# Four small lots instead of two for the compressed page cache, and cached pages of sample attention on one DMA queue

### What does this kernel compute?

```python
def nsa_sample(q, gates, cmp_new, slc_new, win_new, cache_cmp, cache_slc, cache_win, page_table,
               cmp_pe, w_cmp, rel_table):
...
    past_cmp = cache_cmp[page_table].reshape(b, npb, BLK, N_KV_HEADS, 2, ATT_HEAD_DIM)
    ckv = jnp.concatenate([compress_blocks(past_cmp, cmp_pe, w_cmp),
                           compress_blocks(jnp.pad(cmp_new, pad).reshape(new_shape), cmp_pe, w_cmp)], axis=1)
    kc, vc = ckv[..., 0, :], ckv[..., 1, :]
    pool = cache_slc.reshape((-1, bpp, BLK, N_KV_HEADS, 2, ATT_HEAD_DIM))
...
        from_pool = pool[phys, pidx % bpp, :, h_ix]
...
    o = nsa_query_block(q, pos, gates, kc, vc, fetch, wkv, wpos, rel_table)
```

### Which lines change?

Setup: the eight groups of pages are worked off in four lots of two groups. Lots 0 and 2 share one `set_out` buffer; lots 1 and 3 have one each, and lot 1's lies where tables and tokens of the setup lay. The tables move to the start of the arena, so the fourth group of pages is loaded only after the tokens and gains have been turned. VectorE sets out six groups in a row, with the additions of the norm between them, and then the last two. ScalarE's first rounding of the tokens waits for TensorE to have done lot 1 in place of all copies. Each product has 64 columns (65 in the last lot) instead of 128 (129), and there are twice as many.

Sample attention: all eight page loads of a sequence and the window load are issued by SyncE; before, ScalarE issued four of the eight for sequences 2 to 7.

```diff
-            LOTS, EIGHT = 2, 8
+            LOTS, EIGHT = 4, 8
             NCOL = N_KV * ALL_PAGES + 1
-            BY_LOT = N_KV * 4 * EIGHT
-            stage = at(0, 4 * 512 * EIGHT)
-            place = [512 * EIGHT * k for k in range(4)]
-            columns = [BY_LOT, BY_LOT + 1]
-            set_out = at(4 * 512 * EIGHT, 2, HD, BY_LOT + 1)
-            TABLES = 32896 - 12288
+            BY_LOT = N_KV * 2 * EIGHT
+            stage = at(0, 32896)
+            place = [12288, 16384, 28800, 8192]
+            columns = [BY_LOT] * (LOTS - 1) + [BY_LOT + 1]
+            set_out = [at(o, 2, HD, n) for o, n in zip((20608, 0, 20608, 12288), columns)]
...
-                    for u in range(8):
+                    for u in range(3):
+                        load_pages(sp, u, 0)
+                    sp.wait_ge(s_xt, 10)
+                    sp.wait_ge(s_g, 2)
+                    for u in range(3, 8):
                         load_pages(sp, u, 0)
...
-                    for u in range(4):
+                    for u in range(3):
                         load_pages(act, u, 4)
                     act.wait_ge(s_fr, 10)
...
                     act.wait_ge(s_xt, 10)
+                    act.wait_ge(s_g, 2)
+                    load_pages(act, 3, 4)
                     act.wait_ge(s_scr, 48)
                     for k in range(KD):
-                        if 2 <= k < 6:
-                            load_pages(act, k + 2, 4)
+                        if 3 <= k < 7:
+                            load_pages(act, k + 1, 4)
                         nrm.square(act, k)
...
-                    act.wait_ge(s_out_of, 16)
+                    act.wait_ge(mm[1], 2)
                     for k in range(KD):
                         act.activation(x.h[:, k, :], xT[:, k, :], ACT.Copy, scale=gain(k)).then_inc(s_xh, 1)
...
-                            pe.wait_ge(s_out_of, 12 + 4 * c if lot else 7 + c)
+                            pe.wait_ge(s_out_of, 4 * lot + 3 + c)
...
-                                                  set_out[r, c, d + odd, 0:n], start=(d == 0), stop=(d == HD - 2))
+                                                  set_out[lot][r, c, d + odd, :], start=(d == 0), stop=(d == HD - 2))
...
+                    def pages_set_out(u):
+                        lot, first = u // 2, 32 * (u % 2)
+                        dve.wait_ge(ld_p[u % 4], 16 * EIGHT * (u // 4 + 1))
+                        for c in range(2):
+                            if lot == 2:
+                                dve.wait_ge(mm[c], 1)
+                            dve.tensor_copy(set_out[lot][:, c, :, first:first + 32],
+                                            stage[:, place[u % 4]:place[u % 4] + 512 * EIGHT].rearrange("p (m c d) -> p c d m", m=32, c=2)[:, c, :, :]
+                                            ).then_inc(s_out_of, 1)
+
+                    for u in range(6):
+                        pages_set_out(u)
+                        if u < 5:
+                            nrm.add(dve, u + 1)
+                    for k in range(6, KD):
+                        nrm.add(dve, k)
                     dve.wait_ge(s_pe, 32)
-                    dve.tensor_copy(set_out[:, :, :, BY_LOT], pe_row.rearrange("p (c d) -> p c d", c=2)).then_inc(s_pe_set, 1)
-                    for u in range(4):
-                        dve.wait_ge(ld_p[u], 16 * EIGHT)
-                        for c in range(2):
-                            pages_set_out(u, c)
-                        if u < 3:
-                            nrm.add(dve, u + 1)
-                    for k in range(4, KD):
-                        nrm.add(dve, k)
-                    for c in range(2):
-                        dve.wait_ge(mm[c], 1)
-                        for u in range(4, 8):
-                            if c == 0:
-                                dve.wait_ge(ld_p[u % 4], 32 * EIGHT)
-                            pages_set_out(u, c)
+                    dve.wait_ge(s_out_of, 12)
+                    dve.tensor_copy(set_out[3][:, :, :, BY_LOT], pe_row.rearrange("p (c d) -> p c d", c=2)).then_inc(s_pe_set, 1)
+                    for u in range(6, 8):
+                        pages_set_out(u)
...
-                    load_cached(sp, 2, 0)
+                    load_cached(sp, 2)
...
-                            load_cached(sp, b + SLOTS, 0)
+                            load_cached(sp, b + SLOTS)
...
-                    act.wait_ge(S["qbd"], 1)
-                    load_cached(act, 2, 1)
                     keys(1)
...
-                        if b + 2 < DEC_BATCH:
-                            act.wait_ge(S["ov"], b)
-                            load_cached(act, b + 2, 1)
```

More of the change, by code:

```diff
@@ L276, in load_pages @@
                                   cache[bass.ds(page, 1), :, :].rearrange("a p n -> (a p) n")).then_inc(ld_p[u % 4], 16)
[L277 to L284, removed]
+            xnat = at(0, 5, D_MODEL)
+            hot = at(5120, LEN_R + LEN_F + LEN_W)
+            gnat = at(8400, 2, P)
+            tabl = at(8700, N_HEADS)
+            tab2 = part("su_tab2", 8720, 2, N_HEADS, dt=F32R)
+            hot_r, hot_w = part("su_hot_r", 8760, LEN_R, dt=F32R), part("su_hot_w", 8760 + LEN_R, LEN_W, dt=F32R)
+            hot_f = part("su_hot_f", 8760 + LEN_R + LEN_W, LEN_F + 8, dt=F32R)
+            assert place[0] >= 8760 + LEN_R + LEN_W + LEN_F + 8
             fr = norm_rows[:, :, :].rearrange("p a n -> p (a n)")
@@ L451, in _ @@
                         dve.tensor_scalar(gT[:, 8 * w:8 * w + 8], gT[:, 8 * w:8 * w + 8], 0.5, None, ALU.mult).then_inc(s_dch, 1)
[L453 to L457, removed]
@@ L1801, in build, with load_cached @@
         s_window = [sem(f"sa_window{k}", True) for k in range(SLOTS)]
-        def load_cached(sp, b, part=None):
-            half = PAGES // 2
-            for j in range(PAGES) if part is None else range(half * part, half * part + half):
+        def load_cached(sp, b):
+            for j in range(PAGES):
                 page = sp.value_load(page_sb[0:1, b * PAGES + j:b * PAGES + j + 1], min_val=0, max_val=N_POOL - 1)
@@ L1809, in load_cached @@
                              .rearrange("a p n -> (a p) n")).then_inc(s_pages[b % SLOTS], 16)
-            if part != 1:
-                sp.dma_start(pgw[b % SLOTS], io["cache_win_kv"][0, b, :].rearrange("(i p) h c d -> p i (h c d)", p=P)
-                             ).then_inc(s_window[b % SLOTS], 16)
+            sp.dma_start(pgw[b % SLOTS], io["cache_win_kv"][0, b, :].rearrange("(i p) h c d -> p i (h c d)", p=P)
+                         ).then_inc(s_window[b % SLOTS], 16)
         def attend_prompt():
```

### What does the profiler show before the change?

How to read it: one execution, slowest core, us unless ns; L and a number is a source line. 1 busy time by engine, 2 the same in 40 slices (tenths; PEclk the granted TensorE clock), 3 DMA queues, 4 the chain that set the end, 5 groups by cost and what they waited for, 6 DMA issues and landing times. The chain is left out here.

```text
span 1878.5 us, 39205 instructions
## 1 busy us (share of the span) xinstructions
PE 1695.3 (90%) x16443; PEld 1587.7 (85%) x16443; DVE 821.0 (44%) x1481; ACT 604.1 (32%) x964; POOL 100.0 (5%) x125
## 2 busy tenths in 40 slices
PE   3489999999979999999869898786997999999997
PEld 2479999999979999997756676456996999999996
DVE  4544344332243125745655665545426344343223
ACT  0132222221134212224337665335316222222122
POOL 0000000000000000101200001441000000000000
PEclk8789999999989999997879999898998999999998
DMA  9724444342211353312252002763311322323321
GB/s 290 252 59 148 150 137 148 112 114 83 87 50 58 84 117 80 78 49 67 66 145 56 26 20 70 243 212 110 95 57 45 88 80 78 88 79 92 91 77 50
DMA packets 260605, 189.34 MB, mean 101 GB/s; under 512 B 30020, under 2 KB 228160, under 8 KB 260323
## 3 DMA queue, kind: packets, MB, share of 16 engines
q1 hardware_dynamic: 247176, 167.13, 30.3%
q10 hardware_dynamic: 13308, 20.47, 3.5%
HBM read 176.14 MB, written 24.81 MB: 107 GB/s over the span
## 5 line engine op out<-in xcount | busy, mean ns | idle before, releaser
L519 PE MATMUL PS<-f_x_h,f_w_h 128*128 128x288 f32 x1408 | 305.4, 299 | 15.6 <-DVE f_w_l L843 8.0
L519 PE MATMUL PS<-f_x_h,f_w_l 128*128 128x288 f32 x1408 | 303.4, 297 | 0.0
L519 PE MATMUL PS<-f_x_l,f_w_h 128*128 128x288 f32 x1408 | 303.4, 297 | 0.0
L519 PEld LDWEIGHTS PS<-f_x_h,f_w_h 128*128 128x128 f32 x1408 | 229.1, 190 | 17.9 <-DVE f_w_l L843 9.2
L519 PEld LDWEIGHTS PS<-f_x_l,f_w_h 128*128 128x128 f32 x1408 | 228.9, 190 | 0.0
L519 PEld LDWEIGHTS PS<-f_x_h,f_w_l 128*128 128x128 f32 x1408 | 228.7, 190 | 0.0
L779 ACT CAST f_w_h<-f_raw 128x1024 fp32r<-128x1024 f32 x88 | 92.2, 1048 | 399.4 <-PE PS L519 347.8
L519 PE MATMUL PS<-f_h_h,f_out_w_h 128*128 128x288 f32 x704 | 150.9, 296 | 0.0
L519 PE MATMUL PS<-f_h_h,f_out_w_l 128*128 128x288 f32 x704 | 150.7, 296 | 0.0
L519 PE MATMUL PS<-f_h_l,f_out_w_h 128*128 128x288 f32 x704 | 150.7, 295 | 0.0
L839 DVE TENSOR_TENSOR f_out_w_l<-f_out_raw,f_out_w_h 128x1408 fp32r<-128x1408 f32 x32 | 52.0, 1625 | 188.7 <-ACT f_out_w_h L773 188.7
(11 more groups left out here) (406 smaller groups left out, 3010.2 us busy)
## 6 DMA issues: line engine op xcount, KB each, us to landing
f_raw<-in_ffn_w_in SPq DMA_DIRECT2D x88, 512.0 KB, 3.9
f_out_raw<-in_ffn_w_out SPq DMA_DIRECT2D x32, 704.0 KB, 4.7
mq_raw<-in_w_in SPq DMA_DIRECT2D x20, 512.0 KB, 3.8
arena<-in_cache_slc_kv SPq DMA_DIRECT2D x40, 256.0 KB, 3.3
arena<-in_cache_cmp_kv ACTq DMA_DIRECT2D x32, 256.0 KB, 9.9
arena<-in_cache_cmp_kv SPq DMA_DIRECT2D x32, 256.0 KB, 10.8
arena<-in_cache_win_kv SPq DMA_DIRECT2D x8, 1024.0 KB, 8.4
mo_raw<-in_w_out SPq DMA_DIRECT2D x16, 512.0 KB, 4.3
```

Of the source, the lines that this page charges most:

```text
L519: m = pe.matmul(PS[:, bank + half, 0:HALF], a[:, wk, :], b[:, xk, half * HALF:(half + 1) * HALF], start=start and j == 0, stop=stop and j ...
```

### How fast was the old version?

| what | value |
|---|---|
| median of 3 executions | 1879.12 us (1878.86 to 1880.3) |
| profiled execution: its own time, its span | 1880.3 us, 1878.5 us |
| TensorE matmul busy | 1695.3 us (90%) |
| VectorE, ScalarE, GpSimd busy | 821.0, 604.1, 100.0 us |
| granted TensorE clock, 68.8 to 74.0 us, and 76 to 110 us | 0.50, 1.00 |
| TensorE busy between 1200 and 1280 us (sample attention) | 61.3 of 80 us |
| GpSimd idle until cached pages landed, sample attention | 47.7 us in 7 waits |

### What happened to the run time?

New time over old: 1.0083, so slower.

The changed kernel takes 1895.28 us (median of 11 executions) against 1879.12 us (11 of the kernel before): ratio 1.0083, 95% interval 1.0062 to 1.0104, slower. The profiled execution has a span of 1890.5 us (1878.5 before), so in that pair the delay at the end is 12 us. The forecast was 1863 us, within 1852 to 1880.

The account below looks back on a forecast made before the run. The prediction took setup's compression as held by TensorE's late start and copies waiting for a buffer, and sample attention by late pages. Its sum was 1879 - 10 (setup) - 6 (sample attention) = 1863 us, range 1852 to 1880.

Parts of the forecast that it names:

- the start: Setup compression: with four lots TensorE can start after the second group of pages, at about 53 us instead of 68.8.
- the cost of one record: Setup compression: a matmul record of 64 columns takes 18 ns plus gaps, from 17 ns for such records elsewhere.
- a term of its own for that, 5 us: Setup compression: 5 us added to the eight half-lots' 41 us for TensorE running at the half clock.
- the price of a half-lot, 5.1 us: Setup compression: at 18 ns a record plus gaps, a half-lot takes 5.1 us, eight take 41 us.
- The strongest way to the other side: Setup: records stay at 30 ns from weight load and issue, TensorE ends near 122 us, kernel 1886 us; chance of slower 0.13.
- what earlier lots are worth: Setup: with four lots the compressed-cache products end at 99 us against 109, 10 us gained.
- copies of later lots no longer wait for TensorE: Setup: copies of later lots need not wait for TensorE to free a buffer; no separate size given.
- 6 us from sample attention: Sample attention: a single queue lands cached pages earlier; loads depend every second step, so three savings of about 2 us.

### Why was the prediction wrong?

**The outcome and its main cause.** The change made the kernel about 16 us slower (1895.28 against 1879.12 us), and all of it comes from the four lots of the compression: with them alone the kernel took 1894.87 us, with the single queue of sample attention alone 1879.44 us. Four lots need twice as many products, each of half the width, and so twice as many instructions that TensorE must be fed. In this stretch TensorE runs 128 matmul records with their weight loads and then stops until the next 16 KB packet of instructions: every 3.73 us when the DMA engines are quiet, about 6.3 us while pages load. Work of sixteen packets took 74 us (51.4 to 125.5), where that of eight had taken 40 us (68.8 to 109.3). In a kernel with products of the same number and width and the same waits, run partly from a loop so that fewer instructions had to be fetched, the stops fell from about 30 to 3.9 us, TensorE ended at 95.5 us, and the kernel took 1864.15 us. That kernel repeats some positions in place of others; it measures time and is not a replacement.

**Right: the start.** The forecast had TensorE begin at 53 us, since two groups of pages suffice and the squares of the norm no longer queue behind four page loads. It began at 51.4 us: both copies of the second group ended at 53, but the key copy alone was enough.

**Right: the cost of one record.** The forecast took 18 ns for a record of 64 columns, from narrower products elsewhere (72 in 1.22 us). At the full granted clock it ran 128 in 2.09 us, 16 ns. At the lower one of the first stretch (0.50, which is 1.2 GHz, between 50 and 60 us) it ran 128 in 3.69 us, 29 ns; the forecast had a term of its own for that, 5 us. In the changed kernel these slower bursts still ended before the beat of 6.3 us, so the term doesn't show beside it. In the looped kernel it can be read: the first 580 records took 11.61 us, about 2 us more than at 16.5 ns each.

**Wrong: the price of a half-lot, 5.1 us.** This is the step that failed. A half-lot is the keys or the values of one lot, 128 products that stand as 256 matmul records, so two packets: 7.5 us at the quiet beat, 12.5 us under page traffic, and 9.3 us on average (74 us over eight). The forecast multiplied the cost of a record within a burst by the number of records and took the stops for a rest ("plus gaps"). The row of the kernel before that it used, 125 records in 3.75 us, had the hint in its bracket: 0.26 us idle, released by "issue", and the bursts around it were 128 records long with starts 4.01 us apart, or 6.2 us apart (80.02 and 86.22) when the DMA had just been busy. 128 records of 128 columns filled 3.75 us of a beat of 4.01 us; 128 of 64 columns fill 2.09 us of one of 3.73 us, and halving the width then buys nothing.

The Trainium skill, "Runtime: NRT & Kernel Launch", section "Instruction fetch mechanics", says that instructions are refilled in blocks of 16 KiB, 256 instructions, by a DMA queue of the sequencer's own. The trace agrees: 16 packets for 4,096 records. The same section calls the cost of crossing a block mostly hidden. In this kernel it is not, 1.63 us of 3.73 are exposed.

**The strongest way to the other side came close by its number, not by its mechanism.** It said that a record might cost 30 ns whatever its width, from weight load and issue, so that TensorE would end near 122 us; it ended at 125.5. The average is indeed 29 ns (3.73 us over 128). But at the full granted clock no burst was that slow (128 in 2.09 us), and the loop, which changes neither weight loads nor widths, ran 732 records in 12.09 us, 16.5 ns each. The time was in the supply of instructions. The forecast gave this side a chance of 0.13. Its working was also a little high: 2,048 records at 30 ns are 61 us, not 64.

**Not the clock either.** The granted clock was low in the first stretch of the changed kernel, so it could be taken for the cause of the long beat there. But the kernel before had a beat of 6.2 us (80.02 to 86.22) at granted clock 1.00, and the changed kernel's 256 records from 90.67 us, which began at 0.50 with the DMA engines 2% busy, took 7.45 us to the next burst, two quiet beats. And the stops go on between 100 and 110 us, where the clock is 1.00.

**Near, but only without the limit of the instruction supply: what earlier lots are worth.** Forecast: 10 us. Between two lots and four, both looped, the feed-forward began 7.6 us earlier (107.58 to 99.97 us), and the medians of ten executions each are 1870.88 and 1864.15 us. The kernel before had paid for its instructions too: with the loop its two lots ended at 102.9 us instead of 109.3.

**Wrong, without effect here: copies of later lots no longer wait for TensorE.** In the changed kernel VectorE's copies of the third lot waited 9.45 us for TensorE to finish the first, because both lots share one buffer. After its start TensorE was released by no copy, so this cost nothing; in the looped kernel the copies did not wait for TensorE.

**Wrong: 6 us from sample attention.** The forecast read the step from the first load to GpSimd's first copy of a page, 13.5 us, against 11.4 us with one queue, and took the difference as gained. The first page copy did come 2.5 us earlier in the step of sequence 3. But a sequence needs its eight pages and its window, 3 MB together, and its scores wait for both. In that step the late load was now the window: its copy began 47.5 us into the stage instead of 47.7. Over the whole stage GpSimd's waits for pages fell from 47.7 to 36.2 us, but those for TensorE rose from 8.3 to 15.5 and those for windows from none to 3.2. The waits had moved, not ended. The stage took 125.8 us with the single queue alone and 125.35 us before. With the four lots the pair came out the same way: 124.7 us with the single queue, 122.0 us with loads on both queues, so no profiled pair shows a clear gain.

**Left open.** In the changed kernel one stop of 6.57 us (TensorE idle until 90.67 us) fell after the page loads were done. The instruction queue moved nothing between 82 and 88 us and one packet between 88.0 and 88.4; what held it was not tried. In the two profiled executions the changed kernel was 16.3 us late at the feed-forward, 12.8 at sample attention (1185.60 against 1172.76) and 12.0 at the end; where the 4 us came back was not looked into.

### What carries over to other kernels?

Where an engine shows short bursts of the same number of records with idle time released by "issue", count the records of a burst and the time from start to start: that beat, times the number of bursts, is a floor that halving the work of each instruction doesn't lower. Splitting a matmul in narrower ones costs instructions; check the beat first. A loop lifts the floor where addresses allow it; a loop whose addresses advance, which a kernel with the right result would need, was not measured here. For loads that a step needs all together, price the last to land, not the first to be used.

### What was not expected of the hardware?

The instruction queue moves 16 KB per packet, which is little, but its beat is long: 3.73 us for 256 records of TensorE with the DMA engines 1% busy (100 to 110 us), about 6.3 us with them full (386 GB/s from 50 to 60 us). So page traffic seems to slow TensorE through its instructions as well; no run changed the traffic alone. The stretches of the changed kernel (us, TensorE busy and its records, granted clock, DMA share, GB/s):

```profile
50.00:60.00 10.00, 6.16 (x220) 0.50 1.05 386
100.00:110.00 10.00, 5.37 (x336) 1.00 0.01 3
90.00:94.00 4.00, 3.33 (x124) 0.50 0.02 4
```

Idle time was not used to fetch ahead. TensorE had nothing to do for 21.9 us before its first product of the compression at 51.43 us, no packet moved on the instruction queue in that time, and yet TensorE stopped after 136 records.

A loop of 80 matmul and 80 weight-load records taken three times removed most of the stops: in the same stretch of 50 to 127 us the instruction queue moved 8 packets, two of them for the stage behind, instead of 16:

```profile
q8 instruction: 8, 0.13, 0.8%
```

The Trainium skill, "Advanced Engine Details and Errata", section "ISA Cache", gives TensorE 128 KB for instructions, and 16 KB to 256 of them in a cache line. By that figure the 160 records of the loop are about 10 KB, an estimate, so that they run without new packets fits the page but doesn't test the size.
